# A one-core hybrid decoder step: linear-attention heads interleaved, residual and expert-query transfers reordered, scores stored from ScalarE's queue

## The diff under test

In `stage_hgrn` the loops over heads are written out. The projections f and q of head i+1 are cut into pieces and put into the tile loop of head i; the normalization of head i-1 is put into the passes of head i; q, k and gate get two buffers, and the recurrence's output goes straight to its place in `branch`. PSUM is divided anew: two banks for all projections, four for scores, one for outputs and transposes, one for state changes. The first two weight tiles are sent ahead of the constants.

```diff
-            with pe.Fori(0, 4) as i:
-                pe.wait_ge(w_loaded[1], 32 * i + 16)
-                pe.wait_ge(o_ok, after(NT * i))
-                pe.wait_ge(dss, after(i))
-                project(pe, w[1], keep["xT"], pz[3:6], f_z, THIRDS)
...
+        pieces = (("f0", "f1"), ("f2", "f3"), ("f4",), ("f5", "q0"), ("q1",), ("q2",), ("q3",), ("q4",), ("q5",))
...
+            whole(0, "f")
+            whole(0, "q")
+            for i in range(4):
+                values(i)
+                if i:
+                    mean(i - 1)
+                whole(i, "g")
+                scores(i, 0)
                 pe.wait_ge(v_ok, after(3 * i + 3))
                 for t in range(NT):
                     if t < NT - 1:
...
+                        change(i, t, 0)
+                        scores(i, t + 1)
+                        change(i, t, 1)
...
+                    if i < 3:
+                        for x in pieces[t]:
+                            third(i + 1, x[0], int(x[1]) // 2, int(x[1]) % 2)
+                    outputs(i, t)
+            mean(3)
```

A piece such as "f0" is half the 8 contraction steps of one third of the tokens. DVE gets the matching order:

```diff
+            for i in range(4):
+                junction(i)
+                pick(i, 0)
                 for t in range(NT):
                     if t < NT - 1:
+                        states(i, t)
+                        pick(i, t + 1)
+                    if t == 0:
+                        expand(i)
+                    if i and 1 <= t <= 3:
+                        finish(i - 1, t - 1)
+                    if t == 4:
+                        if i < 3:
+                            forget(i + 1)
+                        fade(i)
+                    if t == 6 and i < 3:
+                        scan(i + 1)
+            batches(3)
+            for c in range(3):
+                finish(3, c)
```

In `stage_experts` the x rows go to rows 0 to 3 and 8 to 11 of the group's `branch` in two halves, and the transposed normalized tokens go to `xT`:

```diff
-        hT, hx = xT, groups[2][0:NS, 16 * 320:16 * 320 + D].rearrange("p (k n) -> p k n", k=KD)
-        xnT = [x[:, 0:KD, :] for x in branch]
+        hT = [x.rearrange("p (a c) n -> p a c n", a=3)[:, 0:3:2] for x in branch]
+        hx = groups[1][0:NS, 6144:6144 + D].rearrange("p (a c n) -> p a c n", a=2, c=4)
+        xnT = xT
...
+                    if unit.n == 18:
+                        yield plan.one("M", 16).slot
+                        sp.wait_ge(v_z, after(28 * g + plan.one("M", 15).z + 1))
+                        sp.wait_ge(var_ps, after(g + 1))
+                        for j, t, n in plan.tiles:
+                            for a in range(2):
+                                sp.dma_start(h_of(g, j, n)[:, a], io["x_all"][t * P:t * P + n, a * 512:(a + 1) * 512].rearrange("p (c n) -> p c n", c=4)).then_inc(x_loaded, 16)
                     yield from weights(sp, k, io["w_merge"][(3 * dc + nb) * P:(3 * dc + nb + 1) * P, :], 12 * P, unit.slot - 8)
...
-            yield plan.out - 1
-            sp.wait_ge(v_z, after(28 * (g + 1)))
-            for j, t, n in plan.tiles:
-                sp.dma_start(h_of(g, j, n),
-                             io["x_all"][t * P:t * P + n, :].rearrange("p (k n) -> p k n", k=KD)).then_inc(x_loaded, 16)
```

The scores are stored by ACT, right behind the copy, and no longer by SP:

```diff
@@ rest_act, s_copy
                 act.activation(s_ev[c % 2][:, first:plan.full], banks[g][2 + c % 2][:, first:plan.full], ACT.Copy).then_inc(s_ok, 1)
+                yield plan.query + plan.query_step * c + 9
+                act.wait_ge(s_ok, after(16 * g + c + 1))
+                cols = slice(c * P, (c + 1) * P)
+                act.dma_start(io["s_scratch"][g * GW + first:g * GW + plan.full, cols].rearrange("(j p) k -> p j k", p=P),
+                              s_ev[c % 2][:, first:plan.full].rearrange("p (j k) -> p j k", k=P)).then_inc(s_stored[c % 2], 16)
+                if plan.full < GW:
+                    for half in range(2):
+                        act.dma_start(io["s_scratch"][8 * P + half * NS:8 * P + half * NS + NS, cols],
+                                      s_ev[c % 2][0:NS, 2 * P:3 * P]).then_inc(s_stored[c % 2], 16)
```

The choice of experts and the samples are due at other slots, and the key pages of batch b+1 come in two halves, each behind its own use in batch b (`sc_half`, `sc_ps`):

```diff
-CHOOSE = {3: PLAN1.end - 253, 6: PLANS[2].end - 637}
+CHOOSE = {3: PLAN1.end - 249, 6: PLANS[2].end - 633}
...
-    first = CHOOSE.get(t, 26 if t == 1 else 14)
+    first = CHOOSE.get(t, 26 if t == 1 else 20)
...
@@ choose_sp
-            yield choose_at(t, 8)
+            yield choose_at(t, 14) - 10
...
-                yield choose_at(t, 12)
+                yield choose_at(t, 14) - 6
...
@@ sample_pool
-                yield SAMPLE + BATCH * b - 12
+                yield SAMPLE + BATCH * b - 6
...
-                    yield SAMPLE + BATCH * b - 12 + n
+                    yield SAMPLE + BATCH * b - 6 + n
...
@@ sample_sp
+                if b + 1 < DB:
+                    yield at + 6
+                    sp.wait_ge(sc_half, after(b + 1))
+                    yield from keys(b + 1, 0, at + 6)
...
+                if b + 1 < DB:
+                    yield at + 13
+                    sp.wait_ge(sc_ps, after(b + 1))
+                    yield from keys(b + 1, 1, at + 13)
```

More of the change, by code:

```diff
@@ L310, in _ @@
                         last.then_inc(ds, 1)
-                pe.wait_ge(sq_ok, after(i + 1))
-                for c, (off, n) in enumerate(THIRDS):
-                    last = pe.matmul(pz[c][:, 0:n], mean_w[:, :], sq[:, off:off + n], start=True, stop=True)
-                last.then_inc(ms, 1)
+                    if i < 3:
[3 more added lines that the diff above has]
+            mean(3)
@@ new lines, in _ @@
+            for c in range(3):
+                forget(0, c)
+            log(0)
+            for c in range(3):
+                query(0, c)
+            for i in range(4):
+                junction(i)
+                keys(i, 0)
+                for t in range(NT):
+                    if t < NT - 1:
+                        keys(i, t + 1)
+                    if i < 3:
+                        if t in (0, 1, 3):
+                            forget(i + 1, (0, 1, 1, 2)[t])
+                        if t == 5:
+                            log(i + 1)
+                        if t in (4, 6, 8):
+                            query(i + 1, t // 2 - 2)
+                    out(i, t)
+                act.wait_ge(o_ok, after(NT * i + NT))
@@ L354, in _ @@
-                act.wait_ge(o_ok, after(NT * i + NT))
-                act.activation(sq[:, :], o[:, :], ACT.Square).then_inc(sq_ok, 1)
-                act.wait_ge(ms, after(i + 1))
-                for c, (off, n) in enumerate(THIRDS):
-                    last = act.activation(std[:, off:off + n], pz[c][:, 0:n], ACT.Sqrt, bias=keep["eps"][:, 0:1])
-                last.then_inc(sd_ok, 1)
+                    last = act.activation(sq[:, off:off + n], keep["branch"][c][:, i, :], ACT.Square)
+                last.then_inc(sq_ok, 1)
@@ L361, in _ @@
+            root(3)
         @block.vector
@@ new lines, in states @@
+            def states(i, t):
+                for c in range(2):
+                    dve.wait_ge(ds, after(17 * i + 2 * t + 2))
+                    dve.wait_ge(st_ok, after(17 * i + 2 * t + c + 1))
+                    if c == 0:
+                        dve.wait_ge(o_ps, after(NT * i + max(t - 1, 0)))
+                    else:
+                        dve.wait_ge(s0_used, after(8 * i + t))
+                    end = t * P + c * 64 + 63
+                    dve.scalar_tensor_tensor(state[:, (2 * t + c + 1) % 4, :], state[:, (2 * t + c) % 4, :], decay[:, end:end + 1],
+                                             p_ds[c], ALU.mult, ALU.add).then_inc(st_ok, 1)
@@ new lines, in batches @@
+            def batches(i):
+                dve.wait_ge(tmp_ok, after(2 * i + 2 + (i < 3)))
+                dve.wait_ge(ds, after(17 * i + 17))
+                dve.wait_ge(o_ps, after(NT * i + NT))
+                for hf in range(2):
+                    last = dve.tensor_tensor(s_new[:, 4 * hf:4 * hf + 4, :], s_new[:, 4 * hf:4 * hf + 4, :],
+                                             pa[1][:, 512 * hf:512 * hf + 512].rearrange("p (b v) -> p b v", b=4), ALU.add)
+                last.then_inc(dss, 1)
@@ new lines, in finish @@
+            def finish(i, c):
+                off, n = THIRDS[c]
+                if c == 0:
+                    dve.wait_ge(sd_ok, after(i + 1))
+                dve.reciprocal(sq[:, off:off + n], sq[:, off:off + n]).then_inc(rs_ok, 1)
+                dve.wait_ge(rs_ok, after(6 * i + 2 * c + 1))
+                y = keep["branch"][c][:, i, :]
+                dve.scalar_tensor_tensor(y, y, gain[:, 0:1], sq[:, off:off + n], ALU.mult, ALU.mult).then_inc(rs_ok, 1)
+                dve.wait_ge(rs_ok, after(6 * i + 2 * c + 2))
+                last = dve.tensor_tensor(y, y, gate[i % 2][:, off:off + n], ALU.mult)
+                if c == 2:
+                    last.then_inc(y_ok, 1)
```

461 lines of the change are left out of this document (259 added, 202 removed).

## The computation

```python
xn = rmsnorm(x, norm1_g)
z  = xn @ w_in                               # 9 projections side by side
y_conv = conv_branch(...)                    # GLU, depthwise convolution of width 31, LayerNorm, SiLU
y_hgrn = hgrn_branch(...)                    # gated linear recurrence, 4 heads of 128 x 128 state
y_att  = attn_fn(...)                        # forgetting attention; the samples read paged caches
merged = sum_b sigmoid(gate_b) * (y_b @ w_branch[b])
h = x + merged @ w_out
xh = rmsnorm(h, norm2_g)
q = xh @ wq; s = q . keys                    # 8 heads, 2 halves, 128 keys each
eidx, w = top-16 of the sums of two top-16   # 128 experts for each token
hid = sum_d xh * u[eidx]                     # rows of 1024
h = h + sum_k gelu(hid) * w * v[eidx]
y = rmsnorm(h, final_g)
```

## The kernel as it stood

| | us |
|---|---|
| median of 3 runs | 4415.23 |
| lowest, highest | 4409.96, 4416.18 |
| the profiled execution, its own time | 4421.57 |
| its span, first to last instruction | 4419.7 |
| mean granted clock of PE | 0.848 of full |

### One profiled run, no edit

One profiled execution on the slowest core, in us unless ns is written; L12 is line 12 of the kernel. 1 busy time (PEld: TensorE's weight loads), 2 busy tenths in 40 slices (PEclk: granted clock), 3 DMA queues, 4 the chain that ended last, 5 costly groups with the idle time before them and its releaser, 6 DMA issues.

```text
span 4419.7 us, 52947 instructions
## 1 busy us (share of the span) xinstructions
PE 3549.1 (80%) x18525; PEld 2676.9 (61%) x18525; DVE 2709.2 (61%) x5686; ACT 2292.7 (52%) x4217; POOL 1437.9 (33%) x1160
## 2 busy tenths in 40 slices
PE   7999799998778998886888777799769666666666
PEld 5666576575666666764555656667657445555554
DVE  3555435315899785734674589698453866756744
ACT  3222111113766464754555567656475576666665
POOL 0000000001343232434544344334333446545653
PEclk9999899999899999897887789999889676666666
DMA  2000122247999999999999999999999999999997
GB/s 82 29 29 29 57 88 91 100 129 253 354 384 396 364 373 351 408 396 373 360 349 360 369 409 406 396 401 417 362 419 370 421 418 421 421 421 421 421 417 316
DMA packets 293636, 1390.22 MB, mean 315 GB/s; under 512 B 35112, under 2 KB 100328, under 8 KB 153094
## 3 DMA queue, kind: packets, MB, share of 16 engines
q0 software_dynamic: 158720, 1143.02, 63.8%
q1 hardware_dynamic: 134669, 244.09, 15.8%
HBM read 1353.41 MB, written 33.95 MB: 314 GB/s over the span
## 4 chain that ended last, share of the span: by engine, by line
PE 38%; DMA 24%; DVE 11%; ACT 8%; issue 4%; SPq 2%; POOL 2%; ACTq 0%; DVEq 0%; POOLq 0%
DMA p_ring<-in_peer_uv,p_idx 12%; PE psum L1359 8%; PE psum L2028 8%; DMA group<-in_peer_uv,p_idx 6%; PE psum L1438 4%; DVE p_ring L2106 4%; PE psum L1363 4%; PE psum L1404 2%; SPq L1319 2%; PE psum L973 2%; DMA group<-in_x_all 2%; ACT p_ring L2072 2%; DMA t_w<-in_w_query 1%; DMA t_w<-in_w_merge 1%; PE psum L1889 1%
## 5 line engine op out<-in xcount | busy, mean ns | idle before, releaser
L2009 POOL DMA_INDIRECT p_ring<-in_peer_uv,p_idx x806 | 990.3, 1229 | 1325.8 <-PE psum L2028 1206.7
L2028 PE MATMUL psum<-ident,p_ring 128*128 128x128 f32 x5944 | 1002.2, 325 | 410.4 <-ACT p_ring L2072 409.8
L2106 DVE CUSTOM_DVE_ANT_0 p_ring<-p_ring,p_xn 128x1024 f32<-128x1024 f32 x806 | 980.2, 1219 | 540.2 <-DMA p_ring<-in_peer_uv,p_idx 527.2
L2028 PEld LDWEIGHTS psum<-ident,p_ring 128*128 128x128 f32 x5944 | 840.0, 169 | 603.3 <-ACT p_ring L2072 523.8
L2072 ACT ACTIVATE p_ring<-p_ring,p_act_w 128x1024 f32<-128x1024 f32 x743 | 853.7, 1149 | 24.3
L2066 ACT ACTIVATE p_gl<-p_hid 128x1 f32<-128x1 f32 x1088 | 217.5, 200 | 1040.1 <-DVE p_hid L2106 1037.5
L2009 POOL DMA_INDIRECT group<-in_peer_uv,p_idx x282 | 368.2, 1306 | 984.4 <-issue 553.8
L2028 PE MATMUL psum<-ident,group 128*128 128x128 f32 x2112 | 368.5, 333 | 140.8 <-ACT group L2072 140.5
L1359 PE MATMUL psum<-group,t_w 128*128 128x384 f32 (+1 forms) x1344 | 448.3, 478 | 22.1 <-DMA t_w<-in_w_merge 22.1
L2106 DVE CUSTOM_DVE_ANT_0 group<-group,p_xn 128x1024 f32<-128x1024 f32 x282 | 343.4, 1220 | 199.4 <-DMA group<-in_peer_uv,p_idx 197.3
L2028 PEld LDWEIGHTS psum<-ident,group 128*128 128x128 f32 x2112 | 306.5, 173 | 209.5 <-ACT group L2072 187.3
(11 more groups left out here) (332 smaller groups left out, 4493.1 us busy)
## 6 DMA issues: line engine op xcount, KB each, us to landing
t_w<-in_w_merge SPq DMA_DIRECT2D x72, 768.0 KB, 8.3
t_w<-in_w_query SPq DMA_DIRECT2D x45, 576.0 KB, 7.6
group<-in_cache_kT SPq DMA_DIRECT2D x64, 256.0 KB, 6.7
group<-in_cache_v SPq DMA_DIRECT2D x64, 256.0 KB, 3.4
p_ring<-in_peer_uv,p_idx POOLq DMA_INDIRECT x806, 12.0
t_w<-in_w_conv SPq DMA_DIRECT2D x24, 512.0 KB, 6.9
t_w<-in_w_outs SPq DMA_DIRECT2D x24, 512.0 KB, 7.7
t_w<-in_w_fox SPq DMA_DIRECT2D x24, 512.0 KB, 25.4
```

The lines of the kernel that those rows point to most:

```text
L2009: pool.indirect_dma_start(row[g], None, io["peer_uv"], bass.IndirectOffsetOnAxis(ap=idx[:, u, c:c + 1], axis=0)).then_inc(row_loaded[g], 16)
L2028: last = pe.matmul(acc[u][:, k * P:(k + 1) * P], row[given[at][0]][:, D + k * P:D + (k + 1) * P], ident[:, :], start=(c == 0 and k % 4 == ...
L2106: dve.tensor_tensor_reduce(out=row[g][:, 0:D], in0=row[g][:, 0:D], in1=xn[:, u, :], scale=1.0, scalar=0.0, op0=ALU.mult, op1=ALU.add, accu ...
```

## Expected

PE was taken to bound the recurrence, DVE its tile loop, and DMA transfers the expert slots. Terms -35 - 12 - 6 - 12 gave -65 us, from the median 4415.23 to 4350; range 4322 to 4388.

## Timing with the edit

Run time went down by 1.8%.

The changed kernel took 4333.66 us, median of 4 runs (4331.63 to 4341.14), against 4415.7 us for the kernel before, also 4 runs (4409.96 to 4417.04). The ratio is 0.982, with a 95% interval of 0.9803 to 0.9837: 82 us less. The forecast was 4350, its range 4322 to 4388. The profiled execution has a span of 4330.1 us, against 4419.7.

The account below looks back on a forecast made before the run.

Parts of the forecast that it names:

- Part 1: Recurrence: interleaved heads take 423.9 us against 454.9, first weights go some 3 us earlier; -35, bounds -15 and -55.
- the stalls: Recurrence, tile loops of three heads: PE waits for DVE some 2 us a head, 6 us in the sum.
- the tail: End of the recurrence after the last pick: 23.4 us loses about 2, as the mean no longer follows the state changes.
- Rival B: Recurrence: heads don't interleave, PE stalls in each loop, the last head pays 15 us; 4370 us, chance 0.11.
- Part 2: Output stretches of groups 1 and 2: earlier loads of residual rows cut waits for x; -12, bounds 0 and -18.
- missing to 1.01: Slots: DMA share short of 1.01, taken as what better order can win; 21, 8.7, 6 and 27 us in four stretches.
- a wait for M18: Group 2's output stretch: weights queued behind x on SP's queue cost half of the gain; wait under 12 us.
- Part 3: Choosing experts: an earlier load of scores removes DVE's 14.65 us wait at tile 2; -6, bounds 0 and -14.65.
- Part 4: Samples: gathers due 6 slots ahead, not 12, end POOL's wait for DVE's sum; -12, bounds 0 and -27.
- Part 5: Score stores moved from SP's to ACT's queue: worth 0 at the transfer bound, bounds +10 and -6.
- rival C: Groups 1 and 2: ACT is blocked by its score stores, about 5 us in 32 steps; slower, 4510 us, chance 0.05.
- Rival A: Slots: transfers take all, waits only move, so only the recurrence's gain is left; 4380 us, chance 0.20.

Follow-up runs that it names:

- the spread order: The changed kernel with the last head's normalization made earlier, plus residual rows loaded two at a time ahead of M18's, M19's and M20's weights: 4326.18 us.

## Afterwards

### Why the prediction was right, and what in it was wrong

Right: the sign, the size (predicted 65 less, measured 82; 4334 lies 16 below the forecast and in the range), and that part 1 would be about half of it.

**Part 1** was predicted at -34, said as -35, and was -37.7 with a kernel of its own, -38.6 in the profile. Its steps one by one: PE's 95.0 us of work a head at full clock, measured 95.4; a period of 95 to 98 us, measured 95.8; a granted clock near 1.00, measured 1.00; last loop 48, measured 46.4 with the first scores; 3 us from the earlier first weight, measured 3.0. Wrong were the stalls, 6 us in all, of which there were none (0.4 us idle a head), and the 2 us that I took off the tail, which stayed at 23.3. The 3.3 us of normalization that I put on DVE in three periods fitted in. Rival B (the heads don't interleave) falls with the two windows. I named DVE's 9.9 us in the last loop as a cost and did not ask whether it had to be there: the edit that moves it ends the stage 11.9 us earlier.

**Part 2** was the term most undersized: -12 predicted, upper bound -18; undone alone it costs 26 us. I had taken what is "missing to 1.01" as the price of a wait, 8.7 us in 201 to 213, and reckoned no such share for group 2. Compare the kernel with the rows late, which differs in nothing else. There 201 to 213 takes 51.7 us at a share of 0.84, in the changed kernel 33.2 at 1.01. Of these 18.5 us 8.8 are the missing share. The others are transfers that are no longer made there: the rows themselves, 1.6 MB, which moved into 146 to 201 and didn't make it longer (183.2 us in both), and gathers, for which 213 to 309 takes 4.2 us more. Some 14 us are left in group 1, where I took 8.7. In group 2 621 to 633 takes 24.3 us less, 600 to 621 9.6 more and 633 to 707 7.1 more, some 7 us where I took 3.3. I expected half of that gain to go to a wait for M18. The wait came, at 7.95 us, under my 12, and it was the price that I had named, somewhat less than half.

**Part 3**: -6 predicted; undone 17 by the medians, of which the slots put 9.3 down to it. The same rule was at fault. The wait was 14.65 us of DVE with all dot products behind it, and the stretch got 12.2 shorter. I had taken less than half of the bound, because only 21 us of transfers were missing over 348 us. That average doesn't price this wait: in 130 to 146 PE is busy for all of the 61.90 us that are left, at a share of 0.94, so PE's work is the limit there and the wait was lost nearly whole.

**Part 4**: -12 predicted, undone 14. The size is right, the working only half, so that the size is luck in part. POOL's wait for the sum went, as forecast, and DVE now waits for the gathers for 13.0 us, as forecast too. But six of the eight batches still take 47 to 51 us (48 to 54 before), where I wanted them to leave 51 behind, and the share is 0.97, where I wanted more. The eight together take 23.6 us less, and 15.8 of that come from the sixth and the last; why from these stays open. The halves of the key pages, which I mentioned and gave no term, are needed for the gain: alone the later gathers show none.

**Part 5**: 0 predicted, 2.3 measured, which is nothing. ACT's issues took 366 and 610 ns, at most 889, so rival C (5 us each, 4510) is out: its own counter-row was the better one. What I didn't see is in the profiles only: some 5 us later start of the slots, made up for in them.

**Rival A** (the transfers take all, 4380) was the strongest, and it failed: parts 2 to 5 brought 44 us where it gives 0. Two things speak for it in part: the stretches beside the gains gave some of them back, and with 9 slots for 6 POOL waits 36.0 us for the sum at no cost. The two edits to the order of the rows don't bear on it, as PE's wait stayed in both.

Do the parts add up? In the slots of the profiles, undone parts 2, 3, 4 and 5 take 25.6, 14.9, 12.0 and 8.3 us more than the changed kernel, 60.8 together, and the kernel before takes 57.0 more. That agreement is weaker than it looks. The kernel with the new recurrence alone, which lacks just parts 2 to 5, takes only 46.7 us more in the slots. By the medians the four cost 59 us one by one and bring 40 to 44 together. Whether they overlap or this is noise, the runs don't tell. Of the start, 38.4 us of part 1 arrive as 32.7, with 4.6 of the gap coming back when SP stores the scores.

### What to carry to other kernels

A loop that another engine paces is room for the bound engine: filling PE's waits with the next head's projections was worth 38 us of 455, and none of the other edits to that stage was worth anything without it. Near the limit of the DMA engines the mean share doesn't price a wait. Look for the engine that is busy all through the stretch. Where that was PE (slots 130 to 146 and 600 to 621), a wait that stopped it cost about its whole length: 14.65 us of waiting came with 12.2 more, 7.95 with 9.6 more. Where POOL had rows gathered ahead, 36.0 us of its waiting cost nothing. When an edit is made to remove a wait and the time stays, look first whether the wait is gone; it may stand one step further on. When two edits serve one stretch, try each alone and both together: here neither alone showed a gain.

### What was not expected of the hardware

SP's queue was held by six loads of residual rows for 19.48 us in group 2 and 25.50 in another order, while in the spread order the same kind of pair took 0.93, 12.03 and 4.84 us. The same instruction's issue thus lasts from 0.38 to 9.85 us. Size alone doesn't set it, as two equal loads of 256 KB in one row of six took 0.38 and 9.69 us; what else does, no run here shows:

```profile
L1444 SPq DMA_DIRECT2D group<-in_x_all x18: 378/529/9850, 799.4 to 2982.0; - x18
```

Scores stored from ACT's queue never took over 0.89 us to issue, in the same stretches in which SP's stores took up to 4.64 in the kernel before. With SP storing them in the changed kernel the longest was 2.11. No run here tells whether that is the queue or the moment of the issue.
